# Order of the last normalisations in a mixture-of-experts stage on one core, and where the samples' scale and shift are loaded

## The chip, the cores and the metric

The kernel runs on one core of a Trainium2 chip. The metric is device time in microseconds. The engines are TensorE (PE), VectorE (DVE), ScalarE (ACT), GpSimd (POOL) and SyncE (SP); in this stage SP and POOL issue the DMA transfers.

## The reference, cut to what matters

The whole program is one step of a decoder trunk: attention and a gated recurrence, then a mixture of experts (MoE), then a final norm. It handles 1024 prompt tokens and 64 sample tokens (8 sequences of 8), 1024 features wide. Only the last lines matter here.

```python
def _final(x, c, g, w, b):
    sh, sc = _ada(c, w, b, 2)
    return _rmsnorm(x, g) * (1.0 + sc) + sh
...
    h = _rmsnorm(x, norm2_g) * (1.0 + sc2) + sh2
    x = x + gt2 * _moe(h, ...)      # top-2 experts of 512 hidden units for each token
...
    y_prompt = _final(yp, c_prompt, final_g, ada_final_w, ada_final_b)
    y_sample = _final(ys, c_sample, final_g, ada_final_w, ada_final_b)
```

The prompt has one scale and one shift for all its tokens. The samples have one of each per sequence, so theirs are a 64 x 1024 tile each.

## The kernel before, in words

`route` picks the experts, sorts the assignments of tokens to experts and packs them into blocks of 128 slots. How many blocks there are depends on the data; here it is 21, and the code calls it `count`. `route` also leaves small integers for the next stage: `count` at `R_NU`, `count - 1` at `R_NU + 1` and, at `R_NU + 2` and `R_NU + 3`, which of two row buffers the last block but one and the last block use.

`experts` is the last stage and has one instruction stream per engine. For block n:

- SP loads the weights of the block's expert (L2378).
- POOL gathers the tokens (`tokens`, L2711) and the gates (`gated`, L2714).
- PE transposes the tokens of block n + 1 (`turn`, L2776) while it multiplies block n (L2788, L2789), and raises the semaphore `t` once per transposed block. The transposes use the buffers `X[0]` and `X[1]` in turn.
- ACT computes the silu (L2839).
- DVE multiplies gate and up projection (L2876), copies transposes out of PSUM (L2867, L2881) and writes the block's result to `Y` (L2893).
- POOL adds `Y` to the rows of `yslot` in device memory (`added`, L2718). When that has landed it reads back those prompt rows that are now complete (`regathered`, L2725, semaphore `f`). DVE and ACT apply the final norm, and POOL stores the rows to `y_prompt` (`stored`, L2732, semaphore `od`).

So the final norm of block n - 2 happens inside body n, and two blocks are left over when the loops end. The norm is split: `squares` on ACT (L2844 to L2848) sums the squares and takes the root. `normed` on DVE (L2902 to L2910) has seven small operations and one wide one, L2910; a wide addition of the shift follows (L2916 in `finish`). A block needs all eleven in order; `sums`, `ms`, `sd` and `rs` exist once, so the norms run in the same order on both engines.

After the loops DVE goes through the untaken turns of the loop up to 32 blocks, raises `end` (L2922), waits for the samples' scale and shift (`ns`), scales, and then finishes the last block but one, the samples, and the last block. SP waits for `end` before it loads scale and shift into `X[0]` and `X[1]` (L2697), then waits for the last `added` and loads the samples' rows (L2699), and stores `y_sample` when DVE raises `so` (L2701). POOL's order of issue is written out by hand: for the last block `added(20)`, `regathered(20)`, `stored(19)`, `stored(20)`, counting blocks from 0. It ends with waits for `od` and `gt`, and then all engines meet at the end of the `Block` (L2677): each has a `DRAIN` instruction and an event semaphore there.

Of the kernel before, what the change touches and what calls it, by code (L numbers as in the profile page):

```python
# [13 lines left out]
I32 = mybir.dt.int32  # L14
ALU = mybir.AluOpType
# [3 lines left out]
P = 128  # L19
# [4 lines left out]
NS = DB * DS  # L24
# [14 lines left out]
A_TOT = 2 * T  # L39
# [2107 lines left out]
NP = 32  # L2147
# [4 lines left out]
R_W1, R_W2, R_D1, R_D2, R_BE, R_TOK, R_CH, R_LOW, R_NU, R_LG = (O_RT + n for n in (0, 16, 32, 48, 64, 96, 128, 160, 200, 208))  # L2152
# [228 lines left out]
def route(k):  # L2381
# [7 lines left out]
    o = 31744  # L2389
# [33 lines left out]
    with nc.Block() as block:  # L2423
# [35 lines left out]
        def _(ve):  # L2459
# [119 lines left out]
            ch.step(ts(cmpp, begin[0:1, :], tot, None, ALU.is_lt))  # L2579
            ch.step(ve.tensor_reduce(odd_count, cmpp, AX.X, ALU.add))  # L2580
            ch.step(ve.scalar_tensor_tensor(odd_count, odd_count, 2.0, tot, ALU.mult, ALU.subtract))
            ch.mark(ve.tensor_copy(ar.view(R_NU + 2, 1, p=1, dt=I32), odd_count))
            ch.mark(ts(ar.view(R_NU + 3, 1, p=1, dt=I32), odd_count, -1.0, 1.0, ALU.mult, ALU.add))
            ch.step(ts(base, base, float(HP), None, ALU.mult))
# [45 lines left out]
def experts(k):  # L2630
# [6 lines left out]
    o = 3 * 3 * W_E  # L2637
# [12 lines left out]
    y_prompt, y_sample = t["y_prompt"].rearrange("o s d -> (o s) d"), t["y_sample"].rearrange("b s d -> (b s) d")  # L2650
    mod = t["mod"]
    STEPS = 7
    names = "t xt g u sg h ht htc y yc next yo gt f sqa sqb ms sd fc fo od st ns xs so os end scale".split()
    s = {n: k.sem("ex_" + n) for n in names}
    s_x = [k.sem(f"ex_x{b}") for b in range(2)]

# [20 lines left out]
    with nc.Block() as block:  # L2677
        @block.sync
        def _(sp):
            count = sp.value_load(used, min_val=A_TOT // P, max_val=NP)  # L2680

            def load(n):
                load_expert(sp, k, n, (s["g"], s["u"], s["y"]))

            def rest(n):

                if n < NP:
                    with sp.If(count > n):
                        load(n)
                        rest(n + 1)  # L2690

            for n in range(1, SURE):
                load(n)
            rest(SURE)
            sp.wait_ge(s["end"], 1)
            for dst, col in ((sc_s, 7), (sh_s, 6)):
                sp.dma_start(dst, mod[1:1 + DB, col * D:(col + 1) * D].unsqueeze(1).broadcast_to([DB, DS, D])).then_inc(s["ns"], 16)  # L2697
            sp.wait_ge(s["yo"], count * 16)
            sp.dma_start(x_s, tile_rows(t["yslot"], NT - 1)).then_inc(s["xs"], 16)  # L2699
            sp.wait_ge(s["so"], 1)  # L2700
            sp.dma_start(y_sample, out_s).then_inc(s["os"], 16)  # L2701
            sp.wait_ge(s["os"], 16)
# [130 lines left out]
        @block.scalar  # L2833
        def _(act):
            def body(n, b, first):
                act.wait_ge(s["g"], n + 1)
                if not (isinstance(n, int) and n == 0):
                    act.wait_ge(s["h"], 2 * n)
                act.activation(sg, ps[:, 2, :], ACT.Silu).then_inc(s["sg"], 1)  # L2839
                if not isinstance(n, int):  # L2840
                    spreads(n - 1, rows[:, b, :])

            def squares(d, src, r):
                act.activation(junk[0:r], src[:, 0:D // 2], ACT.Square, accum_out=sums[0:r, 0:1]).then_inc(s["sqa"], 1)  # L2844
                act.wait_ge(s["sqa"], d)
                act.activation(junk[0:r], src[:, D // 2:D], ACT.Square, accum_out=sums[0:r, 1:2]).then_inc(s["sqb"], 1)
                act.wait_ge(s["ms"], d)
                act.activation(sd[0:r], ms[0:r], ACT.Sqrt).then_inc(s["sd"], 1)  # L2848

            def spreads(d, src):  # L2850
                act.wait_ge(s["f"], d * 16)
                squares(d, src, P)

            count, before, place = loops(act, body)
            spreads(before, rows[:, bass.ds(place, 1), :].rearrange("p o d -> p (o d)"))
            act.wait_ge(s["xs"], 16)
            squares(count, x_s, NS)
            place = act.value_load(ar.view(R_NU + 3, 1, p=1, dt=I32), min_val=0, max_val=1)
            act.wait_ge(s["f"], count * 16)
            squares(count + 1, rows[:, bass.ds(place, 1), :].rearrange("p o d -> p (o d)"), P)  # L2860

        @block.vector
        def _(ve):
            def columns(n, b):

                ve.wait_ge(s["t"], n + 1)
                ve.tensor_copy(XT[b].rearrange("p a b -> p (a b)"), ps[:, 0:2, :].rearrange("p a b -> p (a b)")).then_inc(s["xt"], 1)  # L2867

            def body(n, b, first):
                ve.wait_ge(s["sg"], n + 1)  # L2870
                ve.wait_ge(s["u"], n + 1)
                if not (isinstance(n, int) and n == 0):
                    ve.wait_ge(s["ht"], 2 * n)
                for half in range(2):
                    cs = slice(half * 256, half * 256 + 256)
                    ve.tensor_tensor(hh[:, cs], sg[:, cs], ps[:, 3, cs], ALU.mult).then_inc(s["h"], 1)  # L2876
                if not (isinstance(n, int) and n == 0):
                    ve.wait_ge(s["y"], n)
                for half in range(2):
                    ve.wait_ge(s["ht"], 2 * n + half + 1)  # L2880
                    ve.tensor_copy(hT[:, 2 * half:2 * half + 2, :].rearrange("p a b -> p (a b)"), ps[:, (4, 7)[half], 0:256]).then_inc(s["htc"], 1)  # L2881
                columns(n + 1, 1 - b)
                if isinstance(n, int) and n == 1:
                    ve.wait_ge(s["next"], 48)
                    ve.scalar_tensor_tensor(sc, sc, 1.0, fg, ALU.add, ALU.mult).then_inc(s["scale"], 1)  # L2885
                    ve.wait_ge(s["scale"], 1)
                if not isinstance(n, int):
                    finish(n - 1, rows[:, b, :])
                ve.wait_ge(s["y"], n + 1)
                if not first:  # L2890
                    ve.wait_ge(s["yo"], (n - 1) * 16)
                ve.wait_ge(s["gt"], n * 16 + 16)
                ve.scalar_tensor_tensor(Y[b], ps[:, 5:7, :].rearrange("p a b -> p (a b)"), wslot[:, bass.ds(n, 1)] if not isinstance(n, int) else wslot[:, n:n + 1], G, ALU.mult, ALU.mult).then_inc(s["yc"], 1)  # L2893

            def normed(d, x, scale, to, r):

                def step(j, ins):
                    ins.then_inc(s["fc"], 1)
                    ve.wait_ge(s["fc"], d * STEPS + j)

                ve.wait_ge(s["sqb"], d)
                step(1, ve.tensor_scalar(ms[0:r], sums[0:r, 0:1], sums[0:r, 1:2], 1.0 / D, ALU.add, ALU.mult))  # L2902
                ve.tensor_scalar(ms[0:r], ms[0:r], EPS, None, ALU.add).then_inc(s["ms"], 1)
                ve.wait_ge(s["sd"], d)
                step(2, ve.reciprocal(rs[0:r], sd[0:r]))
                step(3, ve.tensor_tensor(tm[0:r], rs[0:r], rs[0:r], ALU.mult))
                step(4, ve.tensor_tensor(tm[0:r], tm[0:r], ms[0:r], ALU.mult))
                step(5, ve.tensor_scalar(tm[0:r], tm[0:r], -0.5, 1.5, ALU.mult, ALU.add))
                step(6, ve.tensor_tensor(rs[0:r], rs[0:r], tm[0:r], ALU.mult))
                ve.scalar_tensor_tensor(to, x, rs[0:r], scale, ALU.mult, ALU.mult).then_inc(s["fc"], 1)  # L2910

            def finish(d, x):

                normed(d, x, sc, x, P)
                ve.wait_ge(s["fc"], d * STEPS + STEPS)
                ve.tensor_tensor(x, x, sh, ALU.add).then_inc(s["fo"], 1)  # L2916

            ve.sem_inc(s["fc"], STEPS)
            columns(0, 0)
            ve.wait_ge(s["gt"], 16)  # L2920
            count, before, place = loops(ve, body)
            ve.sem_inc(s["end"], 1)  # L2922
            ve.wait_ge(s["ns"], 32)
            ve.scalar_tensor_tensor(sc_s, sc_s, 1.0, fg[0:NS], ALU.add, ALU.mult).then_inc(s["scale"], 1)
            finish(before, rows[:, bass.ds(place, 1), :].rearrange("p o d -> p (o d)"))
            ve.wait_ge(s["scale"], 2)
            normed(count, x_s, sc_s, out_s, NS)
            ve.wait_ge(s["fc"], count * STEPS + STEPS)
            ve.tensor_tensor(out_s, out_s, sh_s, ALU.add).then_inc(s["so"], 1)
            place = ve.value_load(ar.view(R_NU + 3, 1, p=1, dt=I32), min_val=0, max_val=1)  # L2930
            x = rows[:, bass.ds(place, 1), :].rearrange("p o d -> p (o d)")
            normed(count + 1, x, sc, x, P)
            ve.wait_ge(s["fc"], count * STEPS + 2 * STEPS)
            ve.tensor_tensor(x, x, sh, ALU.add).then_inc(s["fo"], 1)

# [71 lines left out]
```

## Time and profile before

| | |
|---|---|
| time, median of 3 runs | 1696.98 us (1696.61 to 1702.0) |
| time of the profiled execution | 1696.92 us |
| its span, first to last instruction | 1695.2 us |
| outside the span | 1.7 us |
| PE busy | 1499.5 us, 88% of the span |
| DVE busy | 884.3 us, 52% |
| expert stage, first token gather to the end | 1169.5 to 1695.2 us |
| blocks | 21 |
| last matrix product of the last block | begins at about 1657.6 us |

Times in the profile are counted from the first instruction. An engine's name with a q (DVEq, POOLq, SPq) is its instruction queue: waits, register work, branches, drains and the issue of SP's transfers. "DMA to landing" is from the start of the issuing instruction to the raised semaphore.

### The profile page before, as it was taken

How to read it: one execution, taken by the hardware profiler on the slowest of the kernel's cores; microseconds unless marked ns; L12 is line 12 of the kernel's file. 1: busy time of each engine (PE TensorE's matmuls, PEld its weight loads, DVE VectorE, ACT ScalarE, POOL GpSimd, SP SyncE). 2: the span in 40 equal slices, each digit the busy share in tenths (PEclk: the TensorE clock that was granted, in tenths of full speed). 3: DMA queues.
4: the chain of work that ended last, by engine and by line, in shares of the span. 5: the costliest groups of instructions: out<-in, count | busy, mean ns of one | idle time of the engine just before them, and what ended most of it. 6: DMA issues, size and time to landing. Idle time of an engine off the chain costs nothing. (4 is left out here: it accounts for less than half of the span.)

```text
span 1695.2 us, 23114 instructions
## 1 busy us (share of the span) xinstructions
PE 1499.5 (88%) x8428; PEld 786.0 (46%) x8429; DVE 884.3 (52%) x2104; ACT 450.1 (27%) x917; POOL 228.3 (13%) x210
## 2 busy tenths in 40 slices
PE   5998899999999989998779998924999999999991
PEld 3764434555644457775445744412333333333330
DVE  2224469999999955444227626764232233333323
ACT  4113442321111144542236432310022221122221
POOL 0001001110000000001132510101122222222221
PEclk9999999999999999999889899955999999999996
DMA  9113112542333250008457075517999999999983
GB/s 354 66 52 87 51 50 76 178 140 90 123 136 134 89 198 1 1 1 348 199 213 279 19 233 180 199 29 286 385 376 381 380 379 383 390 381 381 380 311 87
DMA packets 136609, 340.08 MB, mean 201 GB/s; under 512 B 15777, under 2 KB 26297, under 8 KB 133882
## 3 DMA queue, kind: packets, MB, share of 16 engines
q1 hardware_dynamic: 114714, 234.74, 38.5%
q0 software_dynamic: 21792, 103.95, 17.4%
q8 instruction: 66, 1.08, 0.3%
q14 instruction: 37, 0.30, 0.1%
HBM read 288.35 MB, written 49.78 MB: 199 GB/s over the span
## 5 line engine op out<-in xcount | busy, mean ns | idle before, releaser
L2788 PE MATMUL banks<-arena 128*64 x1008 | 439.2, 595 | 4.9 <-issue 3.2
L2789 PE MATMUL banks<-arena 128*64 128x512 f32 x1008 | 439.3, 595 | 0.0
L1220 PE MATMUL banks<-arena 128*128 128x512 f32 (+2 forms) x896 | 346.5, 544 | 0.9 <-ACT arena L1349 0.9
L2788 PEld LDWEIGHTS banks<-arena 128*64 128x64 f32 x1008 | 136.7, 137 | 282.3 <-issue 282.3
L1506 DVE TENSOR_SCALAR_CACHE_REDUCE arena<-arena 128x384 uint8<-128x384 f32 (+3 forms) x224 | 246.1, 1142 | 3.4
L1220 PEld LDWEIGHTS banks<-arena 128*128 128x128 f32 x896 | 168.6, 191 | 167.7 <-issue 121.4
L2876 DVE TENSOR_TENSOR arena<-arena,banks 128x256 f32<-128x256 f32 x42 | 15.8, 418 | 263.3 <-PE banks L2789 263.3
L2789 PEld LDWEIGHTS banks<-arena 128*64 128x64 f32 x1008 | 136.7, 137 | 0.0
L2839 ACT ACT_TABLE_LOAD x20 | 25.7, 1283 | 283.0 <-PE banks L2789 243.5
L1781 DVE CUSTOM_DVE_ANT_0 arena<-banks,arena 128x512 f32<-128x512 f32 (+3 forms) x96 | 51.5, 575 | 78.8 <-PE banks L1716 78.7
L1739 PEld LDWEIGHTS banks<-arena 128*128 128x128 f32 x576 | 68.0, 192 | 23.5 <-ACT arena L1836 17.8
L1739 PE MATMUL banks<-arena 128*128 128x64 f32 x576 | 73.9, 278 | 0.0
L1377 ACT ACTIVATE arena<-banks 128x363 f32<-128x363 f32 (+2 forms) x40 | 20.9, 523 | 198.6 <-PE banks L1220 198.6
L1204 PE MATMUL banks<-arena 128*128 128x292 f32 x256 | 64.9, 417 | 3.5 <-PEq L151 3.5
L1592 DVE SCALAR_TENSOR_TENSOR arena<-arena 128x512 f32<-128x512 f32 (+3 forms) x84 | 51.9, 618 | 29.4 <-ACT arena L1412 24.4
L685 PE MATMUL banks<-arena 128*128 128x512 f32 x128 | 57.3, 601 | 2.3 <-ACT arena L744 2.3
L1829 ACT ACTIVATE arena<-arena 128x1024 f32<-128x1024 f32 (+7 forms) x64 | 49.1, 768 | 38.4 <-DVE arena L1781 38.4
L1204 PEld LDWEIGHTS banks<-arena 128*128 128x128 f32 x256 | 49.6, 194 | 18.5 <-issue 3.6
L2301 PE MATMUL banks<-arena 128*128 128x512 f32 x128 | 57.5, 603 | 0.0
L1184 POOL TENSOR_TENSOR arena<-arena 9x512 f32<-9x512 f32 x12 | 15.2, 1263 | 296.1 <-ACT arena L1385 296.1
L2893 DVE SCALAR_TENSOR_TENSOR arena<-banks,arena 128x1024 f32<-128x1024 f32 x21 | 27.0, 1284 | 50.8 <-PE banks L2789 45.9
L1265 PE MATMUL banks<-arena 64*128 64x512 f32 (+3 forms) x192 | 40.0, 520 | 11.6 <-ACT arena L1412 11.2
(442 smaller groups left out, 1985.1 us busy)
## 6 DMA issues: line engine op xcount, KB each, us to landing
arena<-in_w SPq DMA_DIRECT2D x63, 2048.0 KB, 23.1
arena<-in_ada_w SPq DMA_DIRECT2D x12, 2048.0 KB, 8.1
arena<-in_w_in SPq DMA_DIRECT2D x6, 2048.0 KB, 8.5
arena<-in_ada_final_w SPq DMA_DIRECT2D x4, 2048.0 KB, 8.1
arena<-in_x_prompt SPq DMA_DIRECT2D x4, 1024.0 KB, 8.5
arena<-in_x_prompt SPq DMA_DIRECT2D x8, 512.0 KB, 4.2
tmp_yslot<-arena POOLq DMA_DIRECT2D x8, 512.0 KB, 5.0
tmp_h<-arena POOLq DMA_DIRECT2D x8, 512.0 KB, 3.2
```

The costliest lines, as they stand in the source:

```text
L685: ins = pe.matmul(ps[0:r, 4 + c, :], turned_to(i)[:, a, 0:r], wa[:, a, c * 512:(c + 1) * 512], start=(a == 0), stop=(a == 3))
L1204: ins = pe.matmul(ps[0:r, b + v, 0:WI], hT[:, a, i * P:i * P + r], wi[:, a, v * WI:(v + 1) * WI], start=(a == 0), stop=(a == KD - 1))
L1220: ins = pe.matmul(ps[0:m, ring[n] % 2, 0:cols], lhs(a), rhs(a), start=(a == 0), stop=(a == KD - 1))
L1265: ins = pe.matmul(ps[:, 2 + 2 * (m % 2) + v, 0:w], qiT[i % 2][hs, p, :], kiT[hs, c * 512:c * 512 + w], start=True, stop=True)
L1506: ch.mark(ve.tensor_scalar(junk[u], accs_[u], bound(u), None, ALU.is_ge, ALU.add, accum_out=cnt[0:rows, u:u + 1]))
L1592: ve.scalar_tensor_tensor(dst, rl[m % 2][:, v, 0:w], wt, dst, ALU.mult, ALU.add).then_inc(s["acc"], 1)
L1739: ins = pe.matmul(ps[:, 6 + i % 2, h * HD:(h + 1) * HD], PT[q % 4][:, v, :], z[:, u, VC + (h // 2) * HD:VC + (h // 2 + 1) * HD], start=(u ...
L1781: ve.tensor_tensor_reduce(L[n % 3][:, x, c * 512:c * 512 + w], ps[:, 2 * (m % 2) + x, 0:w], ar.view(ACC_AT[tile(n)] + c * 512, w), 1.0, lo ...
L1829: act.activation(L[n % 3][:, x, 0:N], L[n % 3][:, x, 0:N], ACT.Exp, bias=low[:, 0, col], scale=-1.0, accum_out=den[:, col]).then_inc(s["e" ...
L2301: ins = pe.matmul(ps[0:r, OUT[n % 3], :], mT[i % 2][:, a, 0:r], wo[:, a, c * 512:(c + 1) * 512], start=(a == 0), stop=(a == 3))
L2788: pe.matmul(ps[0:HP, bank, :], x[:, 0:HP], Wt[:, bass.ds(at, 1), off:off + width].rearrange("p o a -> p (o a)"), **kw)
L2789: return pe.matmul(ps[HP:P, bank, :], x[:, HP:P], Wt[:, u, off:off + width], **kw)
```

## The change

Five things change, all for the end of the stage. `route` writes one more integer, `count + 1`, at `R_NU + 4`. SP waits until `t` has reached that number, instead of waiting for `end`, before it loads the samples' scale and shift; the semaphore `end` goes. DVE finishes the last block but one straight after the loops, and only then waits for scale and shift and scales. DVE then finishes the last block, and the samples come last. ACT has the same order: last block but one, last block, samples. The matrix products, the loops and POOL's instructions are as they were.

```diff
@@ route, vector
             ch.step(ve.scalar_tensor_tensor(odd_count, odd_count, 2.0, tot, ALU.mult, ALU.subtract))
+            ch.mark(ts(ar.view(R_NU + 4, 1, p=1, dt=I32), tot, 1.0, None, ALU.add))
@@ experts, sync
-            sp.wait_ge(s["end"], 1)
+            turned = sp.value_load(ar.view(R_NU + 4, 1, p=1, dt=I32), min_val=A_TOT // P + 1, max_val=NP + 1)
+            sp.wait_ge(s["t"], turned)
             for dst, col in ((sc_s, 7), (sh_s, 6)):
                 sp.dma_start(dst, mod[...]).then_inc(s["ns"], 16)
@@ experts, scalar
             spreads(before, rows[:, bass.ds(place, 1), :].rearrange("p o d -> p (o d)"))
+            place = act.value_load(ar.view(R_NU + 3, 1, p=1, dt=I32), min_val=0, max_val=1)
+            spreads(count, rows[:, bass.ds(place, 1), :].rearrange("p o d -> p (o d)"))
             act.wait_ge(s["xs"], 16)
-            squares(count, x_s, NS)
-            place = act.value_load(ar.view(R_NU + 3, 1, p=1, dt=I32), min_val=0, max_val=1)
-            act.wait_ge(s["f"], count * 16)
-            squares(count + 1, rows[...], P)
+            squares(count + 1, x_s, NS)
@@ experts, vector
             count, before, place = loops(ve, body)
-            ve.sem_inc(s["end"], 1)
+            finish(before, rows[:, bass.ds(place, 1), :].rearrange("p o d -> p (o d)"))
             ve.wait_ge(s["ns"], 32)
             ve.scalar_tensor_tensor(sc_s, sc_s, 1.0, fg[0:NS], ALU.add, ALU.mult).then_inc(s["scale"], 1)
-            finish(before, rows[...])
+            place = ve.value_load(ar.view(R_NU + 3, 1, p=1, dt=I32), min_val=0, max_val=1)
+            finish(count, rows[:, bass.ds(place, 1), :].rearrange("p o d -> p (o d)"))
             ve.wait_ge(s["scale"], 2)
-            normed(count, x_s, sc_s, out_s, NS)
-            ve.wait_ge(s["fc"], count * STEPS + STEPS)
+            normed(count + 1, x_s, sc_s, out_s, NS)
+            ve.wait_ge(s["fc"], count * STEPS + 2 * STEPS)
             ve.tensor_tensor(out_s, out_s, sh_s, ALU.add).then_inc(s["so"], 1)
-            place = ve.value_load(ar.view(R_NU + 3, 1, p=1, dt=I32), min_val=0, max_val=1)
-            x = rows[:, bass.ds(place, 1), :].rearrange("p o d -> p (o d)")
-            normed(count + 1, x, sc, x, P)
-            ve.wait_ge(s["fc"], count * STEPS + 2 * STEPS)
-            ve.tensor_tensor(x, x, sh, ALU.add).then_inc(s["fo"], 1)
```

## Rows read from the trace of the kernel before

**Rows 1.** The page's first part: busy us, share, instructions.

```profile
PE 1499.5 (88%) x8428; PEld 786.0 (46%) x8429; DVE 884.3 (52%) x2104; ACT 450.1 (27%) x917; POOL 228.3 (13%) x210
```

**Rows 2.** The chain that ended last, its end: start us, us, what.

```profile
1666.43 1.00 POOL arena L2725
1667.42 9.62 issue
1677.28 3.32 DMA out_y_prompt<-arena
...
1685.52 0.96 POOL out_y_prompt L2732
```

**Rows 3.** The end of the block (L2677): each queue's instructions, ns, start.

```profile
L2677 SPq COMPARE_BRANCH  x1: 38/38/38, 1684.0 to 1684.0; - x1
...
L2677 POOLq COMPARE_BRANCH  x1: 38/38/38, 1689.0 to 1689.0; - x1
L2677 POOLq DRAIN  x1: 5087/5087/5087, 1689.2 to 1689.2; - x1
```

**Rows 4.** DVE's timeline at the end: start us, us, instruction, idle before and releaser.

```profile
1658.60 1.28 DVE L2893 SCALAR_TENSOR_TENSOR arena<-banks,arena 128x1024 f32<-128x1024 f32 x1 [2.13 <-PE banks L2789]
1671.54 1.22 DVE L2924 SCALAR_TENSOR_TENSOR arena<-arena 64x1024 f32<-64x1024 f32 x1 [11.65 <-DMA arena<-tmp_mod]
1672.68 0.20 DVE L2902 TENSOR_SCALAR arena<-arena 128x1 f32<-128x1 f32 x1
...
1674.45 1.28 DVE L2910 SCALAR_TENSOR_TENSOR arena<-arena 128x1024 f32 x1 [0.18 <-DVE arena L2909]
1675.77 1.23 DVE L2916 TENSOR_TENSOR arena<-arena 128x1024 f32 x1
```

**Rows 5.** Where DVE raises `end`: L2922 of its queue.

```profile
L2922 DVEq EVENT_SEMAPHORE  x1: 21/21/21, 1664.1 to 1664.1; - x1
```

**Rows 6.** ACT's timeline, squares of the last block but one.

```profile
1656.60 0.63 ACT L2844 ACTIVATE arena<-arena 128x512 f32 x1 [3.67 <-issue]
...
1657.99 0.19 ACT L2846 ACTIVATION_READ_ACCUMULATOR arena<-arena 128x1 f32 x1
```

**Rows 7.** SP's timeline: its last transfers.

```profile
1664.14 1.38 SPq L2697 DMA_DIRECT2D arena<-tmp_mod  x2
1666.18 0.49 SPq L2699 DMA_DIRECT2D arena<-tmp_yslot  x1
1681.05 0.52 SPq L2701 DMA_DIRECT2D out_y_sample<-arena  x1
```

**Rows 8.** L2725 for the last block, then for the one before.

```profile
L2725 POOL DMA_INDIRECT arena<-tmp_yslot,arena x1: 998/998/998, 1666.4 to 1666.4; - x1
...
DMA to landing us min/median/max: 7.3/7.3/7.3
```
```profile
L2725 POOL DMA_INDIRECT arena<-tmp_yslot,arena x1: 953/953/953, 1647.0 to 1647.0; - x1
...
DMA to landing us min/median/max: 4.6/4.6/4.6
```

**Rows 9.** PE's last transposes of tokens, then a stretch's busy us, clock, DMA share, GB/s.

```profile
1650.62 0.38 PE L2776 MATMUL banks<-arena 128*128 128x128 f32 x2
```
```profile
1651.00:1656.00 5.00, 4.84 (x24) 1.76 (x26) 4.49 (x11) 0.20 (x1) 0.00 (x0) 1.00 0.00 2
```

**Rows 10.** L2583, the integer that `route` already writes beside the new one.

```profile
L2583 DVE TENSOR_SCALAR arena<-arena x1: 130/130/130, 1149.0 to 1149.0; 1x1 int32<-1x1 f32 x1
```

**Rows 11.** POOL's drains at the ends of two earlier blocks.

```profile
L2184 POOLq DRAIN  x1: 3772/3772/3772, 1111.4 to 1111.4; - x1
```
```profile
L2423 POOLq DRAIN  x1: 40/40/40, 1117.7 to 1117.7; - x1
```

**Rows 12.** The timeline where a POOL issue falls on a wide DVE operation.

```profile
1179.10 1.23 DVE L2867 COPY arena<-banks 128x1024 f32<-128x1024 f32 x1 [12.45 <-PE banks L2776]
1179.34 1.00 POOL L2711 DMA_INDIRECT arena<-tmp_h,arena  x1 [4.58 <-PE banks L2776]
```

**Rows 13.** POOL's timeline, a token gather late in the stage.

```profile
1602.52 0.94 POOL L2711 DMA_INDIRECT arena<-tmp_h,arena  x1 [0.30 <-issue]
```

More of the change, by code:

```diff
@@ L2652, in experts @@
     STEPS = 7
-    names = "t xt g u sg h ht htc y yc next yo gt f sqa sqb ms sd fc fo od st ns xs so os end scale".split()
+    names = "t xt g u sg h ht htc y yc next yo gt f sqa sqb ms sd fc fo od st ns xs so os scale".split()
     s = {n: k.sem("ex_" + n) for n in names}
@@ L2855, in _ @@
             spreads(before, rows[:, bass.ds(place, 1), :].rearrange("p o d -> p (o d)"))
+            place = act.value_load(ar.view(R_NU + 3, 1, p=1, dt=I32), min_val=0, max_val=1)
+            spreads(count, rows[:, bass.ds(place, 1), :].rearrange("p o d -> p (o d)"))
             act.wait_ge(s["xs"], 16)
-            squares(count, x_s, NS)
-            place = act.value_load(ar.view(R_NU + 3, 1, p=1, dt=I32), min_val=0, max_val=1)
-            act.wait_ge(s["f"], count * 16)
-            squares(count + 1, rows[:, bass.ds(place, 1), :].rearrange("p o d -> p (o d)"), P)
+            squares(count + 1, x_s, NS)
         @block.vector
@@ L2921, in _ @@
             count, before, place = loops(ve, body)
-            ve.sem_inc(s["end"], 1)
+            finish(before, rows[:, bass.ds(place, 1), :].rearrange("p o d -> p (o d)"))
             ve.wait_ge(s["ns"], 32)
             ve.scalar_tensor_tensor(sc_s, sc_s, 1.0, fg[0:NS], ALU.add, ALU.mult).then_inc(s["scale"], 1)
-            finish(before, rows[:, bass.ds(place, 1), :].rearrange("p o d -> p (o d)"))
+            place = ve.value_load(ar.view(R_NU + 3, 1, p=1, dt=I32), min_val=0, max_val=1)
+            finish(count, rows[:, bass.ds(place, 1), :].rearrange("p o d -> p (o d)"))
             ve.wait_ge(s["scale"], 2)
-            normed(count, x_s, sc_s, out_s, NS)
-            ve.wait_ge(s["fc"], count * STEPS + STEPS)
+            normed(count + 1, x_s, sc_s, out_s, NS)
+            ve.wait_ge(s["fc"], count * STEPS + 2 * STEPS)
             ve.tensor_tensor(out_s, out_s, sh_s, ALU.add).then_inc(s["so"], 1)
-            place = ve.value_load(ar.view(R_NU + 3, 1, p=1, dt=I32), min_val=0, max_val=1)
-            x = rows[:, bass.ds(place, 1), :].rearrange("p o d -> p (o d)")
-            normed(count + 1, x, sc, x, P)
-            ve.wait_ge(s["fc"], count * STEPS + 2 * STEPS)
-            ve.tensor_tensor(x, x, sh, ALU.add).then_inc(s["fo"], 1)
 _INS = ["x_prompt", "x_sample", "cache_k", "cache_v", "cache_kidx", "state_hgrn", "page_table", "c_prompt",
```

## The prediction

> **What bounds the kernel now.** I began with the page's busy shares. PE is busy 88% of the span [rows 1], and its part of the expert stage isn't touched by the change: all that can move lies after the last matrix product, in the last 37 us. So the next view is the end of the chain of waits. The reader is to see that it is made of POOL's steps: the read-back of the last block at 1666.43, 9.62 us in which POOL waits, the store of the last block but one at 1677.28, the store of the last block at 1685.52 [rows 2]. The chain stops there, yet the span is 1695.2 us. The instructions at the end of the block tell why: POOL passes its wait for the last store at 1689.0, then its queue drains for 5.09 us from 1689.2 to 1694.3, and 0.9 us later all is over. SP passed its own last wait, for the sample rows, at 1684.0 [rows 3]. So POOL's last store sets the end, and what follows its issue is 3.5 us to land, 0.15 us, 5.09 us of drain and 0.9 us.
>
> Then I asked why the last store is so late. DVE writes the last `Y` at 1658.60 to 1659.88, walks through the untaken turns of the loop and reaches L2922 at 1664.1 [rows 4, 5]. There it waits for the samples' scale and shift, which SP only then requests (1664.14) [rows 7], and gets them at 1671.54: 7.4 us [rows 4]. ACT had the squares of the last block but one ready at 1658.18 [rows 6]. Behind that wait come, in order: scaling 1.14 us, the block but one 4.32 us (1672.68 to 1677.00), the samples 4.05 us (to 1681.05, where SP issues their store), then the last block 4.2 us and 0.28 us until POOL issues [rows 2, 4, 7].
>
> **The change part by part.** I go through the new order with the durations above.
>
> 1. Loads of scale and shift. `t` reaches 22 when PE ends the last transposes, at 1651.0; DMA is at rest until 1656 (share 0.00) [rows 9]. SP has only its two issues of 1.38 us there [rows 7], nothing is queued behind them but its wait for the last `added`, which passes at 1666.2. With 7.4 us as before they are in by 1658.4, 5.7 us ahead of DVE. Cost nothing; the cover is those 5.7 us and another 4.3 us of step 2. If the cover were gone, DVE would wait in front of the last block.
>
> 2. Last block but one. DVE starts it at 1664.15 instead of 1672.68 and ends at 1668.5. POOL has issued the read-back from 1666.43 to 1667.42 and waits for just this [rows 2], so `stored(19)` goes at 1668.8 instead of 1677.28. Scaling (1.14 us) follows on DVE to 1669.6 and hides behind step 3.
>
> 3. The read-back of the last block is late next. It starts at 1666.43, as before, because it waits for `added`, which nothing here touches. It landed after 7.3 us; the one of the block before, alone, after 4.6 us [rows 8]. The difference, 2.7 us, came while 512 KB of scale and shift and 256 KB of sample rows were in flight with it [rows 7]. After the change only the 256 KB remain, a third: 4.6 + 0.9 = 5.5 us, so it lands at 1671.9. Bounds: 4.6 us (1671.0) and 7.3 us (1673.7). `stored(19)` adds 512 KB of traffic, but it is issued 2.4 us behind the read-back on the same queue, so I take the value near the quiet row.
>
> 4. Squares of the last block: 1.58 us on ACT [rows 6] and about 0.2 us for two handovers: 1673.7. Then 4.32 us on DVE: 1678.0. POOL issues 0.28 us later: 1678.3 instead of 1685.52. `stored(19)` landed long before (1668.8 + 3.3).
>
> 5. Samples. DVE has 4.05 us for them, to 1682.1; ACT did their squares while DVE was on the last block. SP issues at 1682.1 and passes its wait 2.9 us later (1681.05 to 1684.0 before [rows 3, 7]): 1685.0, drained at once. So this path moves 1 us later, and is covered by POOL's drain, which ends at 1678.3 + 3.5 + 0.15 + 5.09 = 1687.1. The margin is 2 us.
>
> 6. The extra integer in `route` costs 0.13 us and a gap [rows 10], 0.2 us at most on a chain of small DVE operations; below nothing it can't be. The reads of integers into registers are moved or added where the queues wait anyway.
>
> The sum: 1685.5 - 1678.3 = 7.2 us gained, 0.2 us lost, 7.0 us. The profiled execution took 1696.92 us, the median of the runs is 1696.98. I forecast 1689.9 us. With step 3 at its bounds, 1689.0 to 1691.7.
>
> One rule speaks against this. No POOL issue late in the stage meets a wide DVE operation: the gathers take 0.94 us [rows 13]. The one that did, early on, took 1.00 us beside a 1.23 us copy out of PSUM [rows 12]. After the change the read-back's issue (1666.43) falls on the two wide operations of step 2, each of which reads two tiles of SBUF; no row has that pairing. The Trainium skill, "SBUF — State Buffer", section "SBUF: two separate sides", says that such a DVE operation and a GpSimd operation that reads SBUF exclude each other for the whole instruction. What that would make of the sum is the second rival.
>
> The Trainium skill, "DMA: Bandwidth & Descriptors", section "Anatomy of one DMA — SWDGE (gpsimd) path", fits a transfer by 2.0 us plus its bytes at 436 GB/s. By that, as an estimate, the read-back's 512 KB would land after 3.2 us and the total would be 1687.6; the quiet row has 4.6 us, and the row decides.
>
> **The rivals.**
>
> *The drain is short, and the samples set the end.* POOL's drain was 5.09 us here, 3.77 and 0.04 us at the ends of two other blocks [rows 3, 11], so it isn't a constant of the instruction. If it shrinks by over 2 us, step 5 ends last: 1685.2 + 0.9 = 1686.1, against 1695.2, 9.1 us less and 0.2 us lost: 1688.0. For it: the spread of the rows. Against it: the work ahead of this drain is the same kind of transfer at nearly the same distance.
>
> *The read-back's issue waits for DVE.* POOL would start when the second wide operation ends, 1668.5 instead of 1666.43: 2.1 us later down to the end, 1692.0; if it slips in between the two, 0.8 us and 1690.7. For it: the overlap is new. Against it: 0.06 us in the one overlap that there is.
>
> *The read-back stays slow.* The store of the block but one, 512 KB, takes the place of the 512 KB of scale and shift. Then it lands after 7.3 us or, if the sample rows cost their 0.9 us on top, 8.2: 1691.7 to 1692.6. For it: the amount of data is the same. Against it: the store is issued after the read-back, while the loads came before it.
>
> *The drain grows, and the kernel is slower.* Suppose POOL's queue works its transfers off one after another and the drain is what remains. Then the two stores before the end had at most 17.0 us (1677.28 to 1694.3), 8.5 us each. Four transfers from 1660.2 at 8.5 us end at 1694.2, with nothing gained; above 8.5 us each, the change is slower, and at the longest that the chain leaves one transfer, 10.85 us (1666.43 to 1677.28), the drain would end at 1703.6 and the kernel take 1706.2. Against it: `added`, the two gathers, read-back and store go out in each 22.7 us of the stage, under 5 us each.
>
> **How the numbers follow.** Forecast 0.60; short drain 0.08; issue held by DVE 0.12; slow read-back 0.14; growing drain 0.06. About 0.3%, 5.1 us, is what a measurement of this kernel can tell from no change, so faster means under 1691.9. The forecast and the short drain lie there, six tenths of the held issue and a third of the slow read-back: 0.80. Within 0.3%: the rest of these two and a third of the growing drain, 0.16. Slower: 0.04. The range runs from a little below the short drain, 1687.5, to a little above the slow read-back, 1692.8, which leaves out the growing drain and the outer edges of the others.
>
> **What would show it.** Right: DVE's L2902 within 0.3 us of 1664.2 with no wait for `tmp_mod`; POOL's stores near 1668.8 and 1678.3; the read-back landing in 4.6 to 6 us; a POOL drain of about 5 us from 1682; SP done at 1685. Wrong: an L2725 issue that is longer or later than 1666.4; a landing above 7 us; a drain far from 5 us; a sample store that lands after POOL's drain; or a first expert block that starts over 1 us later than before.

## The result, and the profile after

| | before | after |
|---|---|---|
| median on one chip, 11 executions each | 1702.08 us (1696.61 to 1704.4) | 1694.16 us (1686.22 to 1697.01) |
| profiled execution | 1696.92 us | 1689.78 us |
| its span | 1695.2 us | 1688.0 us |

The ratio is 0.9953, with a 95% interval of 0.9937 to 0.9968: 8.0 us faster (5.4 to 10.7). The forecast was 7.0 us faster, at 1689.9 us. The profiled execution hits that within 0.2 us, but the median lies outside the range of 1687.5 to 1692.8. The hit is luck: the profiled execution is one of eleven of the changed kernel that spread over 10.8 us. So there are two things to explain: where 7 to 8 us came from, and why the level was 4 us off.

First the end of the block, as in [rows 3]. These are three instructions of the queues, with their ns and start.

```profile
L2678 POOLq COMPARE_BRANCH  x1: 38/38/38, 1681.9 to 1681.9; - x1
L2678 POOLq DRAIN  x1: 5087/5087/5087, 1682.1 to 1682.1; - x1
L2678 SPq COMPARE_BRANCH  x1: 38/38/38, 1685.3 to 1685.3; - x1
```

POOL passes its last wait 7.1 us earlier than before, and its drain again takes 5.087 us. SP passes its wait at 1685.3, 1.3 us later than before, under POOL's drain. POOL's timeline and SP's, as in [rows 2, 7]:

```profile
1660.80 1.60 POOL L2720 DMA_INDIRECT tmp_yslot<-arena  x1 [2.44 <-DMA out_y_prompt<-arena]
1667.64 1.04 POOL L2727 DMA_INDIRECT arena<-tmp_yslot,arena  x1 [5.23 <-DMA tmp_yslot<-arena]
1669.35 1.70 POOL L2734 DMA_INDIRECT out_y_prompt<-arena  x1 [0.67 <-DVE arena L2917]
1678.56 0.96 POOL L2734 DMA_INDIRECT out_y_prompt<-arena  x1 [7.52 <-DVE arena L2917]
```
```profile
1651.67 1.36 SPq L2699 DMA_DIRECT2D arena<-tmp_mod  x2
1667.40 0.49 SPq L2701 DMA_DIRECT2D arena<-tmp_yslot  x1
1682.34 0.52 SPq L2703 DMA_DIRECT2D out_y_sample<-arena  x1
```

And DVE's, as in [rows 4]. The wait for `tmp_mod` is gone. The two that are left are the walk through the untaken turns (4.22 us, "issue") and 3.77 us for ACT's squares of the last block.

```profile
1659.24 1.28 DVE L2894 SCALAR_TENSOR_TENSOR arena<-banks,arena 128x1024 f32<-128x1024 f32 x1 [2.14 <-PE banks L2791]
1664.75 0.21 DVE L2903 TENSOR_SCALAR arena<-arena 128x1 f32<-128x1 f32 x1 [4.22 <-issue]
...
1668.99 1.21 DVE L2925 SCALAR_TENSOR_TENSOR arena<-arena 64x1024 f32<-64x1024 f32 x1
1673.97 0.21 DVE L2903 TENSOR_SCALAR arena<-arena 128x1 f32<-128x1 f32 x1 [3.77 <-ACT arena L2848]
...
1677.06 1.23 DVE L2917 TENSOR_TENSOR arena<-arena 128x1024 f32 x1
```

The chain of waits now goes through the last block's own data: the read-back lands after 4.59 us, and then come the squares.

```profile
1667.64 4.59 DMA arena<-tmp_yslot,arena
...
1672.36 0.73 ACT arena L2846 x2
...
1673.21 0.73 ACT arena L2848 x2
```

Below I count from the end of the last `Y` to the end of the span and call that the tail. Before it was 1695.2 - 1659.9 = 35.3 us. After it is 1688.0 - 1660.5 = 27.5 us, so 7.8 us are won in the tail. The last `Y` came 0.6 us later, which leaves 7.2 us between the two spans.

### The profile page after: what moved, and what is told of

The parts are those of the page before. It is cut to its first block and busy times, and to the rows that moved or that the text cites. A ratio compares the mean times of both kernels' runs of the same rounds, so it can differ in the third digit from the quotient of the medians.

```text
span 1688.0 us, 23116 instructions
## 1 busy us (share of the span) xinstructions
PE 1501.1 (89%) x8428; PEld 786.4 (47%) x8429; DVE 884.2 (52%) x2105; ACT 449.9 (27%) x917; POOL 230.7 (14%) x210
## 5 line engine op out<-in xcount | busy, mean ns | idle before, releaser
L1184 POOL TENSOR_TENSOR arena<-arena 9x512 f32<-9x512 f32 x12 | 15.1, 1262 | 296.0 <-ACT arena L1385 296.0
```

## The experiments

All ten kernels were compared with the kernel before in three groups, each on one chip. Unless said otherwise, each is the changed kernel with the edit shown. The tail is read from each kernel's own trace.

| kernel | ratio to before (95%) | median, us | tail, us |
|---|---|---|---|
| the change | 0.9953 (0.9937 to 0.9968) | 1694.16 | 27.5 |
| e1, load late | 0.9949 (0.9920 to 0.9978) | 1690.42 | 30.6 |
| e2, old order | 0.9967 (0.9950 to 0.9984) | 1693.51 | 30.0 |
| e3, drain early | 0.9936 (0.9915 to 0.9958) | 1689.24 | 26.9 |
| e4, drain late | 0.9975 (0.9960 to 0.9990) | 1695.1 | 31.2 |
| e5, drain in the middle | 0.9931 (0.9908 to 0.9954) | 1687.25 | 25.8 |
| e6, PE kept busy | 0.9951 (0.9930 to 0.9971) | 1690.82 | 28.2 |
| e7, the change again | 0.9956 (0.9940 to 0.9972) | 1691.74 | 27.6 |
| e8, e5 and e6 | 0.9950 (0.9934 to 0.9966) | 1691.26 | 26.0 |
| e9, small products | 0.9942 (0.9920 to 0.9965) | 1691.09 | 27.9 |
| e10, e5 and e9 | 0.9934 (0.9910 to 0.9957) | 1690.61 | 25.8 |

The intervals are 5 to 10 us wide, so times can't tell effects of 2 us apart. The tails do better, but not to a tenth: the change, e7, e9 and e6 have the same code behind the last `Y`, and their tails are 27.5, 27.6, 27.9 and 28.2 us.

**e1: the load late again.**

```diff
-            sp.wait_ge(s["t"], turned)
+            sp.wait_ge(s["end"], 1)
@@ vector, after the loops
+            ve.sem_inc(s["end"], 1)
             finish(before, ...)
```

> The changed kernel with one part undone: SP again waits for the end of DVE's loops before it loads the samples' scale and shift; the new order of the norms stays. Counted from the end of the last Y, the span ended after 35.3 us before the change and after 27.5 us with it. Theory: the order brings most of the gain, and the early load brings the rest by leaving the read-back of the last block alone, so here the read-back (L2725 before) lands 6.0 to 7.3 us after its issue instead of 4.6, the last store goes 1.4 to 2.7 us later, and the span ends 28.9 to 30.2 us after the last Y. Rival: the transfers don't hinder each other and only DVE's order counts; then the landing takes 4.6 us and the end is at 27.5 us.

Here is POOL's timeline with the end of the answer for the read-back, and DVE's row for the scaling.

```profile
1671.63 1.42 POOL L2726 DMA_INDIRECT arena<-tmp_yslot,arena  x1 [4.94 <-DMA tmp_yslot<-arena]
1673.72 0.97 POOL L2733 DMA_INDIRECT out_y_prompt<-arena  x1 [0.67 <-DVE arena L2916]
1685.98 0.96 POOL L2733 DMA_INDIRECT out_y_prompt<-arena  x1 [11.30 <-DVE arena L2916]
```
```profile
DMA to landing us min/median/max: 8.0/8.0/8.0
```
```profile
1677.63 1.22 DVE L2925 SCALAR_TENSOR_TENSOR arena<-arena 64x1024 f32<-64x1024 f32 x1 [4.19 <-DMA arena<-tmp_mod]
```

The theory holds, and the size is above its bound. The read-back takes 8.0 us instead of 4.6, the last store is issued 21.2 us after `Y` instead of 18.0, and the tail grows by 3.1 us, to 30.6 where the theory had at most 30.2. DVE's wait for `tmp_mod` is back with 4.2 us, but the squares are ready only at 1681.4, so it costs nothing. With the new order, the early load is worth 3.1 us, and it gains them on the read-back, not on DVE.

**e2: the early load with the old order** of the norms on ACT and DVE (last block but one, samples, last block), that is, the lower half of the diff undone.

> The kernel before with the early load alone: order of the norms as before (last block but one, samples, last block). Theory: without the 7.4 us wait DVE finishes the last block but one 9.7 us after the last Y, but then the samples' rows (landed 10 to 11 us after the last Y, squares 1.6 us) and their pass stand ahead of the last block, whose store goes at about 21.3 us instead of 18.0; the span ends at about 30.8 us after the last Y, so about 3.3 us of the 7.8 us are due to the order. Rival: the wait was everything and the order costs nothing, because the last block's rows land as late as the samples are done: 27.5 us.

```profile
1669.23 0.99 POOL L2727 DMA_INDIRECT arena<-tmp_yslot,arena  x1 [4.96 <-DMA tmp_yslot<-arena]
1672.34 0.97 POOL L2734 DMA_INDIRECT out_y_prompt<-arena  x1 [2.12 <-DVE arena L2918]
1682.94 0.96 POOL L2734 DMA_INDIRECT out_y_prompt<-arena  x1 [9.62 <-DVE arena L2935]
```

The last store is issued 20.6 us after `Y` (1682.94 - 1662.38), and the tail is 30.0 us: 2.5 us of the gain hang on the order, where the theory had 3.3. Each part alone keeps about 5 of the 7.8 us (35.3 to 30.6, 35.3 to 30.0). They overlap, since either takes the 7.4 us wait away from the last block but one.

**e3 and e4: when POOL's drain begins.** In e3 SP waits for `od` in POOL's place, so POOL reaches its drain as soon as the last store is issued. In e4 POOL also waits until the sample rows are stored.

```diff
@@ e3
-            po.wait_ge(s["od"], count * 16)
@@ e3, sync, at the end
+            sp.wait_ge(s["od"], count * 16)
@@ e4, POOL, at the end
+            po.wait_ge(s["os"], 16)
```

> The changed kernel, but POOL doesn't wait for its last store to land before it ends; SP does that instead, behind its own wait for the sample rows. Theory: POOL's drain is 5.09 us of work that begins when it is reached; it then runs from about 19.1 to 24.2 us after the last Y, SP's wait for the sample rows (24.8 us) becomes the last, and the span ends about 25.8 us after the last Y, 1.7 us earlier. Rival: the drain is bookkeeping that can't end before some 5.2 us after the last landing; then it is longer than 5.09 us by what it starts earlier and the end stays at 27.5 us.

> The changed kernel, with POOL also waiting for the sample rows to be stored before it ends, so that its drain is reached 3.4 us later. Theory that the drain is fixed work at the end: it again takes 5.09 us, and the span ends 3.4 us later, 30.9 us after the last Y. Rival, that it is the rest of background work after the last landing: it takes 1.7 us and the end stays at 27.5 us.

The drain in e3, then in e4:

```profile
L2678 POOLq DRAIN  x1: 7337/7337/7337, 1688.9 to 1688.9; - x1
```
```profile
L2678 POOLq DRAIN  x1: 5087/5087/5087, 1690.5 to 1690.5; - x1
```

e4 refutes background work: reached 3.5 us after the landing of POOL's last store (1683.58 + 3.4) instead of 0.2 us, the drain still takes 5.087 us, and the tail grows by 3.7 us. In e3 neither theory is right. The last store is issued at 1688.45 and lands at 1691.8, and the drain, 7.34 us long, ends at 1696.3. So it does wait for POOL's own transfer. But it ends 4.5 us after the landing and not 5.1: 0.6 us of its work lie ahead of the landing, and what they are isn't shown. From the issue of the last store to the end of the drain it takes 7.8 us, against 8.6 us in the changed kernel. The 0.8 us are clear of what tails of one code differ by, since from that issue to the end of the span it takes 8.7 us in e3 and 9.4 to 9.6 us in the change, e6, e7 and e9. The theory had 1.7 us.

**e5: one more drain in the middle**, where POOL waits for DVE anyway.

```diff
                         with po.If(count > n + 1):
                             tokens(n + 2)
+                        with po.Else():
+                            with po.If(count > n):
+                                po.drain()
                         stored(n - 2)
```

> The changed kernel with one more drain of POOL's queue, reached after the read-back of the last block but one is issued, about 12 us before the last Y is written, where POOL has 8.5 us to wait anyway. Theory: a drain waits for POOL's own transfers and then takes time for each transfer since the drain before (3 transfers 0.30 us, 13 transfers 1.12 us, 109 transfers 5.09 us); with 5 or 6 transfers left the last drain takes under 0.6 us, the sample rows set the end, and the span ends about 25.8 us after the last Y instead of 27.5. Rival: the last drain is a fixed 5.09 us; then nothing changes but a drain in the middle, and the end stays at 27.5 us.

The two drains and SP's last wait:

```profile
L2750 POOLq DRAIN  x1: 8743/8743/8743, 1652.0 to 1652.0; - x1
```
```profile
L2678 POOLq DRAIN  x1: 464/464/464, 1687.7 to 1687.7; - x1
L2678 SPq COMPARE_BRANCH  x1: 38/38/38, 1690.9 to 1690.9; - x1
```

The theory holds. With five transfers since the drain before, the last one takes 0.46 us. SP's wait for the sample rows now sets the end, and the tail is 25.8 us, as expected. The drain in the middle takes 8.7 us, ends 4.3 us after the read-back before it has landed (e3's ended 4.5 us after the landing), and delays nothing: the next store goes 3.15 us before the last `Y` ends, against 3.14 us in the changed kernel. e8 and e10, which contain this edit, have tails of 26.0 and 25.8 us. Its median is the lowest of all kernels, 4.5 us under e7 on the same chip. Only 1.8 us of that are explained by the tail. The rest is within what executions differ by, and e8 and e10 don't repeat it: their medians are 1691.26 and 1690.61 us, 0.5 us under e7 and e9 on their chips. That e5 is faster than the change is shown by its tail, not by its times.

**e6: is the spread between executions the clock's?** The executions of one kernel differ by more than the whole gain. In the traces of both kernels and e1 to e5 the stage before the experts ends at different times (first token gather at 1169.5 to 1179.6 us), while from there to the last `Y` it is 490.1 to 490.7 us in all. Nearly all of the spread arises between 761 us (the stage at L1677 ends at 760.8 to 762.9, by DVE's drain there) and the experts, where PE's granted clock falls from 1.00 to 0.50 (from 2.4 to 1.2 GHz) several times, mostly after pauses. e6 fills one pause.

```diff
                 weigh(NPR - 1, c)
+            for _ in range(44):
+                pe.transpose(ps[:, 0, 0:P], k.ident, k.ident)
```

> The changed kernel with 44 transposes of the identity into an unused bank at the end of PE's part of the sample attention stage (behind L2044), where PE otherwise stands still for 5 to 7 us until the recurrence stage begins. For the question why executions of one kernel differ by 10 us and so why the median missed the forecast. Theory: the spread is how long the granted clock stays at half after such pauses; here it stays at 1.00 across the pause, the first stretch of the recurrence stage runs at full clock and the stage, 102.3 to 105.6 us from its first L664 to the end in six traces, takes 2 to 3 us less than the least or the mean of them; the median falls by 2 to 3 us against the changed kernel. Rival: the spread comes from the transfers of those stages, PE's clock is only a sign of it; then the clock row changes and the stage's time doesn't.

The pause and the stretch behind it, by windows (us, busy us of PE, weight loads, DVE, ACT, POOL; granted clock, DMA share, GB/s), in the changed kernel and in e6, and PE's first products:

```profile
883.00:889.00 6.00, 0.00 (x0) 0.00 (x0) 0.07 (x1) 0.00 (x0) 0.00 (x0) 0.62 0.03 5
889.00:895.00 6.00, 5.68 (x13) 3.27 (x14) 1.26 (x10) 4.64 (x6) 4.36 (x5) 0.53 0.80 231
```
```profile
884.00:890.00 6.00, 5.11 (x52) 4.79 (x44) 0.35 (x1) 0.00 (x0) 0.00 (x0) 1.00 0.02 5
890.00:896.00 6.00, 4.79 (x17) 2.67 (x18) 1.26 (x10) 4.07 (x5) 3.79 (x4) 1.00 0.57 195
```
```profile
889.32 1.94 PE L664 MATMUL banks<-arena 128*128 128x128 f32 x8 [6.73 <-PEq L151]
891.16 8.87 PE L685 MATMUL banks<-arena 128*128 128x512 f32 x16
```
```profile
890.89 1.06 PE L664 MATMUL banks<-arena 128*128 128x128 f32 x8 [1.78 <-PEq L151]
892.27 7.13 PE L685 MATMUL banks<-arena 128*128 128x512 f32 x16 [0.31 <-ACT arena L737]
...
904.74 3.70 PE L685 MATMUL banks<-arena 128*128 128x512 f32 x8 [1.10 <-ACT arena L744]
...
910.06 13.97 PE L685 MATMUL banks<-arena 128*128 128x512 f32 x32 [1.19 <-ACT arena L744]
...
923.96 0.68 PE L581 MATMUL banks<-arena 128*64 128x64 f32 x8
```

The clock stays at 1.00 and the first 16 products end 2.2 us sooner after the stage's first product (8.5 us instead of 10.7). In e7, the same kernel without the edit, they take 9.9 us, so the saving is 1.4 to 2.2 us. Then PE waits 1.1 and 1.2 us for ACT (L744). Its next part (L581) begins 33.1 us after the stage's first product, as in the kernel before and in e7; in the changed kernel it was 32.8 us. So nothing of the saving is left there. From DVE's drain at the end of the stage in front to its drain at the end of this one it takes 112.0 us here and 110.4 us in e8, against 108.8 to 112.2 us in the other traces of kernels without this edit up to e7. The saving is turned into a wait, and the median doesn't move against e7 (1690.82 and 1691.74). The rival's outcome came true for this pause, though for another reason than its own: ACT, not a transfer, takes the time back.

**e7: the change again.**

> The changed kernel itself once more, beside the others on one chip, for its median and for another trace. Theory: expert stage from the first token gather to the last Y 490.1 to 490.7 us and tail 27.5 us as in the first trace, while the start of the stage lies anywhere from 1169 to 1180 us; the ratio to the kernel before is 0.9955, 7.5 us. Rival, that the first trace was lucky in its tail: a tail over 29 us.

Tail 27.6 us, expert stage 490.75 us, first token gather at 1172.5 us, ratio 0.9956. The result repeats: 1691.74 against 1699.42 us, 7.7 us.

**e8: e5 and e6 together.**

> The changed kernel with both additions, the early drain of POOL and the transposes of the identity. Theory: they add, 1.7 us at the end and 2 to 3 us at the start of the recurrence stage, so about 4.2 us under the changed kernel and 11.7 us under the kernel before, ratio 0.993. Rival: if neither works, 0.9955.

Ratio 0.9950, where 0.993 was expected. The tail is there (26.0 us), and e6's part isn't.

**e9: the 64 products of 8 columns** (L631; 32 calls in the program, and the trace has two records for each) are where the low clock meets PE with nothing to wait for. These are their rows in the kernel before and in e7:

```profile
927.50 9.85 PE L631 MATMUL banks<-arena 128*128 128x8 f32 x64
```
```profile
927.18 12.46 PE L631 MATMUL banks<-arena 128*128 128x8 f32 x64
```

```diff
                             cs = slice(SEQ + u * DS, SEQ + (u + 1) * DS)
+                            if u % 4 == 0:
+                                pe.matmul(ps[:, b, 0:512], k.ident, Q[:, h, 0:512], start=True, stop=True)
```

> The changed kernel with 8 extra products of 512 columns (identity by part of Q, into a bank that is not yet in use) spread among the 64 products of 8 columns at L631, in the recurrence stage. In the traces so far these 64 take 9.85, 10.8 or 12.5 us, the granted clock goes to half inside them and stays there for the next 10 us, and the stage takes 108.8, 110.1 or 112.2 us with it. Theory: the spread between executions is which work the low clock meets, and this stretch is the largest part of it. Kept at 1.00, the 64 products and their 8 guests take 10 to 11 us, what follows at full clock takes 3.5 to 4 us less, and the stage takes 106 to 108.5 us in every trace; the median falls 3 to 5 us under the changed kernel. Rival: as in the pause that was filled before, another engine takes the time back, and the stage stays at 110 to 112 us, or the 8 products cost what they bring.

One of the eight groups, and the stretch as a window:

```profile
943.54 1.10 PE L632 MATMUL banks<-arena 128*128 128x512 f32 x2
944.48 0.95 PE L633 MATMUL banks<-arena 128*128 128x8 f32 x8
```
```profile
930.00:945.00 15.00, 15.00 (x89) 10.94 (x87) 1.69 (x6) 1.15 (x3) 0.00 (x0) 1.00 0.00 1
```

At a clock of 1.00 the small products start 0.11 us apart, here as in the kernel before (0.21 us at 0.50), so the 64 need 7.3 us, 2.5 to 5.2 us less than in the two rows above. But from its first guest to its last small product the group takes 14.2 us instead of 10 to 11: the eight guests cost 0.9 us each, and I had allowed at most 0.5. The stage takes 111.2 us, and 109.7 us in e10. The rival's last clause holds: they cost what they bring.

**e10: e5 and e9 together.**

> The same with POOL's queue drained early, as the candidate for the fastest version. Theory: tail 25.8 us as before with the early drain, and the shorter recurrence stage: 1.7 and 3 to 5 us under the changed kernel, about 1684 to 1687 us where the kernel before has 1699, ratio 0.992. Rival: only the drain counts, ratio 0.9945.

Ratio 0.9934, tail 25.8 us, median 1690.61 us, 3.6 us above the upper end of what I expected. The drain's part came and the clock's didn't. e5 remains the version to keep, by its tail.

## Why the prediction was right or wrong

**The step that failed: the level of the sum.** I wrote that the profiled execution took 1696.92 us and the median of the runs was 1696.98 us, and took the sum down from there. Both were low draws. Over 66 executions of the kernel before, the times go from 1694.03 to 1707.72 us with a median of 1699.5; 14 of them are at 1696.92 or below. On the chip of the comparison its median was 1702.08. The three executions that I had already showed it, 1696.61, 1696.98 and 1702.0, and I gave that spread no place in the range: it held only the unknown costs of the tail. The term that was wrong is the 1696.9 us, where the comparison measured 1702.1; the gain of 7.0 us lies within the measured 5.4 to 10.7. From 1702.1 less 7.0 us the sum would have been 1695.1, against 1694.2 measured, and against e7's group 1692.4 for 1691.7.

What makes executions differ is narrowed down, not settled. Little of the spread arises in the expert stage or in the tail (0.7 us each, against 10 us for the start of the experts). It arises in front of them, and at L631 the same 64 products need 7.3 us at full clock and take up to 12.5 us where it is low. Over the ten traces of kernels without e9's edit, the stage at L1886 tended to be longer the more time the clock spent at half in it (119.5 and 120.2 us with 20.5 us at half, 123.1 to 123.6 us with 30.7 to 34.1; correlation 0.86), but one trace with 30.7 us at half has 121.2 us, and a correlation isn't a cause. In the stage after it (L478) the correlation is 0.46. But keeping the clock up in one pause didn't shorten the stage behind it (e6), and at L631 the means cost what it saved (e9). Why the clock falls for longer in one execution than in another stays open.

**What bounds the kernel: right.** POOL's last store and the drain behind it set the end in both kernels. That the drain belongs to the sum was read from [rows 3] and is what kept the samples' later store from costing anything.

**Step 1, the early load: right.** SP issued at 1651.7, and DVE never waited for it. The step counts its cover for DVE, and in e1, without it, DVE does wait 4.2 us, but at no cost. What the early load is worth with the new order, 3.1 us, lies on the read-back, where step 3 had counted 1.8 us of it (7.3 to 5.5).

**Step 2: right.** L2903 (L2902 before) began 4.23 us after the last `Y`, as derived from [rows 5], and the store of the last block but one left 1.7 us behind the read-back. Its issue took 1.70 us.

**Step 3, the read-back: right in kind, too dear.** I had 5.5 us of 4.6 to 7.3. It took 4.6 us in the first trace and 5.0 to 5.5 in e3 to e10, all with both parts of the change. Part of what lies above 4.6 is a longer issue (see the rivals). From the end of the issue to the landing it is 3.6 to 4.1 us, against 3.6 us in the quiet row, so the samples' rows on the way cost it at most 0.5 us. What I didn't see is that the transfer before it, `added`, landed after 6.6 us instead of 6.0, which put the read-back's issue 0.6 us later behind `Y`; in the other traces it came 6.7 to 6.9 us behind `Y`. The two errors cancel to 0.3 us, which is luck.

**Steps 4 and 5: right.** From the read-back's landing to the last store's issue 6.3 us, forecast 6.4. SP passed at 1685.3, forecast 1685.0, and was covered by 1.9 us of drain.

**Step 6: nothing to see.** The stage at L2423 took 50.0 us without the extra integer and 47.5 to 49.9 us with it.

**The rivals.** *Short drain*: not so, 5.087 us to the nanosecond. But its reasoning, that the drain isn't a constant of the instruction, was right, and e5 makes it come true on purpose. The argument against it, transfers of the same kind at the same distance, was the wrong one to weigh: what counts is how many went before. The two rows of [rows 11] fit that. The 0.04 us had no transfer of POOL's since the drain before, and the 3.77 us had 18, the last of which was issued as the drain began and landed 3.0 us later. *Issue held by DVE*: a small part is real. The read-back's issue took 1.04 us in the first trace and 1.22 to 1.50 us in e3 to e10, where it began earlier within DVE's first wide operation. In all of them it ended 0.87 us after that operation, as here in e9 (1671.53 and 1672.41):

```profile
1670.25 1.28 DVE L2913 SCALAR_TENSOR_TENSOR arena<-arena 128x1024 f32 x1 [0.17 <-DVE arena L2912]
1670.91 1.50 POOL L2729 DMA_INDIRECT arena<-tmp_yslot,arena  x1 [4.78 <-DMA tmp_yslot<-arena]
```

The store's issue took 1.69 or 1.70 us where it met the scaling (L2925), and 0.97 us in e1 and e2, where DVE stood still then or had finished. By the Trainium skill, "SBUF — State Buffer", section "SBUF: two separate sides", POOL waits for the end of such an operation; the 0.7 us agree with that, as the scaling ends 0.85 us after the store's issue begins. No wait of DVE for POOL shows: in e2 the wide L2912 begins at 1669.52, within the read-back's issue (1669.23 to 1670.22), after its usual gap of 0.18 us. Of the 0.8 to 2.1 us that I priced, at most 0.5 us fall on the chain. *Slow read-back*: not with the load early; e1 shows it at 8.0 us with the load late. *Growing drain*: refuted by the 5.087 us themselves, by e4, where the drain is as long 3.5 us after the last landing as 0.2 us after it, and by e5, where it goes by the number of transfers.

## What to carry to other kernels

When one execution varies by more than the change is worth, forecast the difference, and take the level from the whole set of times, with their spread in the range. Read the end of the program down to its drains: the last transfer may be followed by microseconds of queue work that can be done earlier, in a wait. And when a transfer is moved, look for what it shared the engines with, as here the gain of an early load was made by another transfer.

## What the runs showed of the hardware

- POOL's drain waits for POOL's transfers and takes time that grows with their number since the drain before, though not in proportion. With all of them landed it takes 0.13 us after 1, 0.30 us after 3, 0.46 us after 5, 1.12 us after 13 and 5.09 us after 109. After 16 (L1093) it takes 2.70 us, but there the first 1.3 us lie beside a POOL operation (L1184) that is still running. No run changes the size of the transfers alone, so number and size aren't told apart.
- The issue of an indirect store on POOL takes 0.97 us alone and 1.69 us when it begins while DVE scales one SBUF tile by another. The issue ends 0.85 us after that operation, and 0.87 us in the case of the read-back, whose issue took 1.04 to 1.50 us.
- Keeping PE busy held the granted clock at 1.00 through a pause of 5 to 7 us, in which it falls to half where PE waits. It saved 1.4 to 2.2 us in the products behind it, and the next waits for ACT took them.
- A product of the identity by 512 float32 columns in the midst of products of 8 columns costs 0.9 us at a clock of 1.00.
